# Chunk attention moved ahead of differential attention, in packed steps among the projections

**Profile.** The page is one execution under the profiler, slowest core; times in us unless marked ns, Lnnn a source line. Parts: engine busy times, 40 slices in busy tenths (PEclk is TensorE's granted clock), DMA queues, the critical chain, the costliest instruction groups (busy, mean ns, idle before and its releaser), DMA issues.

```text
span 1223.5 us, 19443 instructions; the slowest of 8 cores (1214.1 to 1223.5 us)
## 1 busy us (share of the span) xinstructions
PE 1078.9 (88%) x6912; PEld 547.3 (45%) x6912; DVE 600.7 (49%) x937; ACT 510.9 (42%) x671; POOL 316.3 (26%) x252
## 2 busy tenths in 40 slices
PE   3999889989887577776899989999999999999994
PEld 1454455555574233333444434444444444444442
DVE  2345226364634744434284656593333333334897
ACT  3453554656565344534546685630131023002442
POOL 3445000000010000000660969492000000000677
PEclk9999998999999667656799999999999999999997
DMA  9904302020476640000300240304314040301123
GB/s 149 197 1 70 70 1 36 1 36 1 62 113 135 131 115 1 1 1 1 104 1 1 32 73 1 49 22 69 43 27 70 1 69 8 62 6 30 69 87 120
DMA packets 40812, 63.14 MB, mean 52 GB/s; under 512 B 2192, under 2 KB 28176, under 8 KB 40720
## 3 DMA queue, kind: packets, MB, share of 16 engines
q0 software_dynamic: 31760, 38.28, 21.3%
q1 hardware_dynamic: 8960, 23.63, 5.7%
HBM read 89.68 MB, written 8.39 MB: 80 GB/s over the span
## 4 chain that ended last, share of the span: by engine, by line
PE 69%; DVE 13%; ACT 8%; issue 7%; DMA 1%; DVEq 1%; POOL 0%; ACTq 0%; POOLq 0%
PE psall L706 57%; PE psall L793 3%; PE psall L918 2%; ACT arena L1015 2%; PE psall L765 2%; ACT arena L1009 2%; PE psall L773 2%; DVE psall L1261 2%; PE psall L712 1%; DMA arena<-x 1%; DVE arena L1301 1%; ACT arena L1040 1%; DVE arena L1170 1%; DVE arena L1387 1%; DVE arena L1171 1%
## 5 line engine op out<-in xcount | busy, mean ns | idle before, releaser
L706 PE MATMUL psall<-arena 128*128 128x512 bf16 (+1 forms) x3584 | 805.6, 384 | 23.5 <-DVE arena L1248 7.6
L706 PEld LDWEIGHTS psall<-arena 128*128 128x128 bf16 x3584 | 350.2, 100 | 442.4 <-issue 73.6
L1073 ACT ACTIVATE arena<-psall 128x1024 f32<-128x1024 f32 x64 | 65.2, 1023 | 300.7 <-PE psall L706 300.1
L1009 ACT ACTIVATE arena<-psall 128x1024 bf16<-128x1024 f32 (+1 forms) x144 | 131.4, 978 | 75.8 <-PE psall L765 75.6
L1362 DVE TENSOR_TENSOR arena<-arena 128x1024 bf16<-128x1024 f32 x64 | 108.1, 1701 | 109.8 <-ACT arena L1073 109.8
L1015 ACT ACTIVATE arena<-psall 128x1024 bf16<-128x1024 f32 (+3 forms) x112 | 75.7, 704 | 90.9 <-DVE psall L1261 60.8
L647 POOL TENSOR_TENSOR arena<-arena 128x1024 f32<-128x1024 f32 x32 | 82.3, 2571 | 64.5 <-ACT arena L1045 64.5
L793 PE MATMUL psall<-arena 128*128 128x129 bf16 x1088 | 81.4, 226 | 15.6 <-DVE arena L1161 11.6
L1387 DVE TENSOR_TENSOR arena<-arena,psall 128x1024 f32<-128x1024 f32 x47 | 57.3, 1219 | 70.8 <-PE psall L706 70.8
L793 PEld LDWEIGHTS psall<-arena 128*128 128x128 bf16 x1088 | 68.7, 101 | 35.2 <-issue 28.6
L649 POOL TENSOR_TENSOR arena<-arena 128x1024 f32<-128x1024 f32 x32 | 79.8, 2493 | 4.9 <-POOL arena L647 0.4
(11 more groups left out here) (119 smaller groups left out, 886.1 us busy)
## 6 DMA issues: line engine op xcount, KB each, us to landing
arena<-x SPq DMA_DIRECT2D x4, 2048.0 KB, 15.6
arena<-w_up POOLq DMA_DIRECT2D x8, 1024.0 KB, 14.4
arena<-w_down POOLq DMA_DIRECT2D x8, 1024.0 KB, 10.9
out<-arena SPq DMA_DIRECT2D x15, 512.0 KB, 2.6
arena<-w_in POOLq DMA_DIRECT2D x6, 1024.0 KB, 11.4
arena<-x POOLq DMA_DIRECT2D x16, 256.0 KB, 19.5
arena<-lnp SPq DMA_DIRECT2D x3, 1024.0 KB, 10.2
arena<-arena SPq DMA_DIRECT2D x32, 64.0 KB, 6.0
```

The source lines that it names most:

```text
L706: i = e.matmul(out, lhs, rhs, start=n == 0, stop=n == len(pairs) - 1)
L1009: empties(e.activation(p[:, :, 0:w], pspair(b)[:, :, 0:w], AF.Exp, scale=0.125), it)
L1073: empties(e.activation(rl[n % 2].rearrange("p (t n) -> p t n", t=2), pspair(b), AF.Relu), it)
```

**Timings so far.**

- time, median of 3 runs: 1227.02 us (1226.44 to 1328.71)
- profiled execution: 1225.08 us
- span of its slowest core: 1223.5 us
- TensorE matmul busy: 1078.9 us (88%)
- VectorE busy: 600.7 us (49%)
- ScalarE busy: 510.9 us (42%)
- GpSimd busy: 316.3 us (26%)
- mean granted TensorE clock, slowest core: 0.929

**Computes.**

```python
def layer(x, mem):                                    # x: 2048 x 1024 per core
    qa, ka, va, qb, kb, vb = split(x @ w_in)           # six blocks of 512 columns
    # (A) 4 heads, each with two q/k pairs of 64 (after rope) and a value of 128;
    #     a query of chunk c (64 tokens) sees every key of chunks 0..c
    p  = softmax(where(k_chunk <= q_chunk, rope(qa) @ rope(ka).T / 8, -inf))
    ya = rms_norm((p[0] - lam * p[1]) @ va) * g * (1 - lambda_init)
    # (B) 8 heads of 64; a query sees its own chunk and the 8 chunks before it
    yb = softmax(qb @ kb_band.T / 8 + rel_bias[clip(q - k, -128, 128)]) @ vb_band
    x  = LN(alpha * x + concat(ya, yb) @ w_o)
    s  = softmax((x @ w_mq) @ (mem @ w_mk).T / 16)     # 4 heads of 256, 256 memory tokens
    x  = LN(alpha * x + (s @ (mem @ w_mv)) @ w_mo)
    return LN(alpha * x + square(relu(x @ w_up)) @ w_down)
```

**Change tried.** Chunk attention now comes first. Its key tiles are packed into 72 steps that, but for the group of the first 512 queries, each fill 512 score columns for each head of the pair; a step has one exponential. Ahead of it stand only the turning of the first half of x, the first chunk values and the chunk queries and keys of the first 512 tokens; everything else of the input projection, the rotary steps included, is now fill among the 72 chunk steps. Differential attention follows with its blocks in rising order and with the memory products and half of the output projection as fills. The last blocks' normalisations (`rs`, `nm`, `dt`) move in among the first units of cross attention. The order of the weight loads and the places of the buffers follow suit.

```diff
-DIFF_SEQ = [7, 0, 6, 1, 5, 2, 4, 3]
+DIFF_SEQ = list(range(8))
 DIFF_UNITS = [("d", g, h, i) for p in range(4) for h in range(4) for g in DIFF_SEQ[2 * p:2 * p + 2]
               for i in [g] + list(range(g))]
 
 
-def chunk_kts(G):
+def chunk_steps(G):
 
     if G == 0:
-        return [0, 3, 1, 2]
-    return [kt for n in range(4) for kt in (4 * G - 4 + n, 4 * G + n)]
+        return [(0,), (1, 3), (2,)]
+    return [(4 * G - 2, 4 * G - 4), (4 * G,), (4 * G - 1,), (4 * G - 3, 4 * G + 2), (4 * G + 1, 4 * G + 3)]
 
 
 def chunk_geom(G, kt):
...
     return max(0, q0 - 128 * kt), min(640, q0 + 512 - 128 * kt)
 
 
-CHUNK_UNITS = [("c", G, hp, kt) for G in range(NG) for hp in range(4) for kt in chunk_kts(G)]
-ATT = DIFF_UNITS + CHUNK_UNITS
-N_DIFF = len(DIFF_UNITS)
-
-ROPE = [(4 * half + c, G) for G in range(NG) for half in range(2) for c in range(4)]
-MASKED = [m for m in range(len(ATT)) if (ATT[m][1] == ATT[m][3] if m < N_DIFF else chunk_geom(ATT[m][1], ATT[m][3])[1] > 576)]
-BIASED = [m for m in range(N_DIFF, len(ATT)) if chunk_geom(ATT[m][1], ATT[m][3])[0] < 256]
+CHUNK_UNITS = [("c", G, hp, kts) for G in range(NG) for hp in range(4) for kts in chunk_steps(G)]
+ATT = CHUNK_UNITS + DIFF_UNITS
+N_CHUNK = len(CHUNK_UNITS)
...
+def segments(m):
+
+    out, at = [], 0
+    for kt in ATT[m][3]:
+        j0, j1 = chunk_geom(ATT[m][1], kt)
+        out.append((kt, at, j0, j1))
+        at += j1 - j0
+    return out
...
+    o += tokens(0)[:4] + [("sin",)] + tokens(0)[4:] + [("xld", t) for t in range(8, 12)] + [("lam", 1)]
+    o += tokens(1) + [("xld", t) for t in range(12, 16)]
+    return o + [("qk", c, 0) for c in range(8, 12)] + [("bt",)] + [("qk", c, 0) for c in range(12, 16)]
...
 def fill_order():
 
-    d = [(("vb", t), 1.72, 0) for t in range(3, NT)]
-    for c in range(8, 16):
-        d += [(("qk", c, G), 1.72, 0) for G in range(NG)]
-    d += [(("mtr", mt), 0.45, 0) for mt in range(2)]
+    def heads(c0, G):
+        return [(("qk", c, G), 1.73, 0) for c in range(c0, c0 + 4)]
+
+    def tokens(G):
+        return [f for t in range(4 * G, 4 * G + 4) for f in ((("xtr", t), 0.5, 0), (("vb", t), 1.73, 0))]
+
+    c = heads(8, 1) + heads(12, 1) + tokens(2) + heads(8, 2) + tokens(3) + heads(12, 2) + heads(8, 3) + heads(12, 3)
+    va = [(("va", t), 1.73, 0) for t in range(NT)]
+    c += va[:8]
+    va = va[8:]
+    for G in range(NG):
+        for n, f in enumerate(heads(0, G) + heads(4, G)):
+            c.append(f)
+            if va and n % 2:
+                c.append(va.pop(0))
+            c.append((("rot",) + f[0][1:], 0.22, 0))
+    c.append((("mld",), 0.0, 0))
+
+    d = [(("mtr", mt), 0.45, N_CHUNK + 5) for mt in range(2)]
     d += [(("km", i), 1.76, 0) for i in range(4)] + [(("vt", i), 1.76, 0) for i in range(4)]
     for h in range(4):
         d += [(("wqt", 2 * h + i), 0.45, 0) for i in range(2)] + [(("kp", h, i), 0.44, 0) for i in range(4)]
-    d += [(("vp", 0, h, mt), 0.44, 0) for h in range(4) for mt in range(2)]
-    c = [(("vp", 1, h, mt), 0.44, 0) for h in range(4) for mt in range(2)]
+    d += [(("vp", half, h, mt), 0.44, 0) for half in range(2) for h in range(4) for mt in range(2)]
     for G in range(2):
-        behind = max(m for m in range(N_DIFF, len(ATT)) if ATT[m][1] == G) + 5
+        behind = max(m for m in range(N_CHUNK, len(ATT)) if ATT[m][1] == 2 * G + 1) + 10
         wo = [(("wh", t, half), 1.75, behind) for t in range(4 * G, 4 * G + 4) for half in range(2)]
         if G == 0:
-            c += wo + [(("ln", 0, 0), 0.0, 0)] + [(("xn", 0, t), 1.0, 0) for t in range(4)]
+            d += wo + [(("ln", 0, 0), 0.0, 0)] + [(("xn", 0, t), 1.0, 0) for t in range(4)]
         else:
-            c += wo[:4] + [(("tr", 0, 0, half), 1.0, 0) for half in range(2)] + wo[4:]
-    return d, c
+            d += wo[:4] + [(("tr", 0, 0, half), 1.0, 0) for half in range(2)] + wo[4:]
+    return c, d
 
 
...
     fills = fill_order()
-    rates = [sum(f[1] for f in fills[0]) / sum(share(m) for m in range(N_DIFF)),
-             sum(f[1] for f in fills[1]) / sum(share(m) for m in range(N_DIFF + 16, len(ATT)))]
+    rates = [sum(f[1] for f in fills[0]) / sum(share(m) for m in range(N_CHUNK)),
+             sum(f[1] for f in fills[1]) / sum(share(m) for m in range(N_CHUNK, len(ATT)))]
...
         if m + 2 < len(ATT):
+            fill(m, 1.0)
             o.extend([("A", m + 2), ("A", m + 3)])
...
-    for m in sorted(later):
-        o.extend(later[m])
-    return o + [f[0] for f in fills[1]]
-
...
+    first = scores(0, wo[8:9], cast(0, 1) + wo[9:10] + affine(0, 1) + wo[10:12])
+    for after, unit in zip((("S", 0, 1), ("S", 0, 1), ("z", 0, 0), ("z", 0, 1), ("z", 0, 2), ("z", 0, 2)), last_blocks):
+        n = first.index(after) + 1
+        while first[n][0] in ("rs", "nm", "dt"):
+            n += 1
+        first.insert(n, unit)
...
-        pieces = [("c", w_in_d, off) for off in (1024, 0, 512, 2560, 1536, 2048)]
+        pieces = [("c", w_in_d, off) for off in (2560, 1536, 2048, 1024, 0, 512)]
...
-                        G, hp, kt = g, h, i
-                        j0, j1 = chunk_geom(G, kt)
-                        for t in range(2):
-                            rows = slice(t * 64, t * 64 + 64)
-                            j = e.matmul(PS[b + t][:, 0:j1 - j0], QKT[rows, 12 + hp, kt * 128:(kt + 1) * 128],
-                                         QKT[rows, 8 + hp, 128 * kt + j0:128 * kt + j1], start=True, stop=True)
+                        G, hp = g, h
+                        for kt, at_, j0, j1 in segments(m):
+                            for t in range(2):
+                                rows = slice(t * 64, t * 64 + 64)
+                                j = e.matmul(PS[b + t][:, at_:at_ + j1 - j0], QKT[rows, 12 + hp, kt * 128:(kt + 1) * 128],
+                                             QKT[rows, 8 + hp, 128 * kt + j0:128 * kt + j1], start=True, stop=True)
                     done(j, it)
...
-                    if m < N_DIFF:
+                    if m >= N_CHUNK:
                         w = 384 if ATT[m][1] == ATT[m][3] else 512
-                        empties(e.activation(p[:, :, 0:w], pspair(b)[:, :, 0:w], AF.Exp, scale=0.125), it)
                     else:
-                        j0, j1 = chunk_geom(ATT[m][1], ATT[m][3])
-                        w = j1 - j0
-                        if m in BIASED:
-                            e.wait_ge(s_bias, BIASED.index(m) + 1)
-                        empties(e.activation(p[:, :, 0:w], pspair(b)[:, :, 0:w], AF.Exp, scale=0.125), it)
+                        w = sum(j1 - j0 for _, _, j0, j1 in segments(m))
+                        if biases(m):
+                            e.wait_ge(s_bias, up_to(m, biases))
+                    empties(e.activation(p[:, :, 0:w], pspair(b)[:, :, 0:w], AF.Exp, scale=0.125), it)
```

More of the change, by code:

```diff
@@ L80, in tokens @@
     def tokens(G):
[L81 to L97, removed]
@@ L142, in fill @@
     def fill(m, part):
-        f = fills[0] if m < N_DIFF else fills[1]
+        f = fills[0] if m < N_CHUNK else fills[1]
         while f and f[0][2] <= m and owed[0] > part * f[0][1]:
+            if f[0][0][0] == "rot" and o[-1][0] == "qk":
+                break
             unit, us, _ = f.pop(0)
@@ L178, in attention_order, with cross_order @@
         values(m + 1)
-    for m in sorted(later):
-        o.extend(later[m])
-    return o + [f[0] for f in fills[1]]
-def cross_order():
+    return o + [f[0] for f in fills[1]], [u for m in sorted(later) for u in later[m]]
+def cross_order(last_blocks):
     o = []
@@ L240 @@
 NORM3 = ["d" if t % 2 == 0 else "p" for t in range(12)] + ["p", "d", "p", "v"]
-ORDER = projection_order() + [("att",)] + attention_order() + [("pairs",)] + cross_order() + mlp_order()
+attention, last_blocks = attention_order()
+ORDER = projection_order() + [("att",)] + attention + [("pairs",)] + cross_order(last_blocks) + mlp_order()
+ROPE = [u[1:] for u in ORDER if u[0] == "rot"]
 BANK_OF = {f"b{i}": (i,) for i in range(8)}
@@ L297, in weight_tables @@
         slot[k] = cycle[(k - 16) % 5]
[L298 to L299 removed]
+    first, last = {}, {}
+    for u in ORDER:
+        if u[0] == "qk":
+            first.setdefault(u[1] // 4, u)
+            last[u[1] // 4] = u
+    opening = {0: ("vb", 0), 1: first[2], 2: first[3], 3: ("va", 0), 4: first[0], 5: first[1], 6: ("km", 0), 7: ("km", 2),
                8: ("vt", 0), 9: ("vt", 2), 10: ("wqt", 0), 11: ("wqt", 4), 12: ("vp", 0, 0, 0), 13: ("vp", 1, 0, 0),
                14: ("wh", 0, 0), 15: ("wh", 0, 1)}
[L302 removed]
+    closing = {0: ("vb", 15), 1: last[2], 2: last[3], 3: ("va", 15), 4: last[0], 5: last[1], 6: ("km", 1), 7: ("km", 3),
                8: ("vt", 1), 9: ("vt", 3), 10: ("wqt", 3), 11: ("wqt", 7), 12: ("vp", 0, 3, 1), 13: ("vp", 1, 3, 1),
@@ L418, in build_program @@
         m_r5 = top[0]
-        at(m_vb)
+        at(m_va)
         xb = [bf16(1024) for _ in range(8)]
[L421 to L425, removed]
         at(m_r5)
@@ L430, in build_program @@
```

(89 more changed lines are left out.)

86 lines of the change are left out of this document (43 added, 43 removed).

**Estimate beforehand.** TensorE was taken to bound the kernel except in the chunk stage, where it waits for VectorE's bias and ScalarE's exponential. The sum was 1227 - 95 + 15 = 1147, said as 1145 us, between 1105 and 1195.

**Effect.** Slower: a run takes 3.8% more time than it did.

The kernel became slower. Its time is 1282.32 us (median of 4 runs, 1271.4 to 1318.41), against 1236.68 us for the kernel before in the same comparison; the ratio is 1.0375, 95% interval 1.0327 to 1.0423. Both kernels have some slower executions, in which the cores of one die run at a lower clock (in that of 1318.41 us cores 0 to 3 had 0.893 to 0.914, and cores 4 to 7 0.945 to 0.952); the ratio leaves these out, and so goes by 1271 to 1274 us and about 1226 us and not by the two medians. The profiled execution took 1274.07 us, with a span of 1272.5 us on its slowest core. That is 49 us more than the 1223.5 us of before.

The account below looks back on a forecast made before the run.

Parts of the forecast that it names:

- What bounds the kernel: Whole kernel: TensorE bounds it except in the chunk stage, 380 to 600 us, busy 155 of 220 us at clock 0.68.
- one density for all: Chunk stage: 105 us of full-clock work at the differential stage's density of 0.85 take 125 us instead of 220, gaining 95.
- What is given back: Differential stage: keeps about 70 of 106 us of fills; 223 us at density 0.85, 247 at 0.77; 15 us lost.
- the forecast's own row for a stretch without fills: Old differential stage, 350 to 380 us, where fills ran out: TensorE busy 23 of 30 us at full clock.
- The way to the other side: Chunk stage: bias and rotary work on VectorE stall steps, 530 us instead of 300, kernel near 1375 us; chance 0.06 slower.

**Why the prediction was wrong.**

The forecast was 1145 us, between 1105 and 1195, and so a gain; measured was a loss of 3.75%, 1274 us in the profiled execution.

**Main cause.** The rotary step takes a projection of the differential queries or keys through four engines: ScalarE casts it, VectorE multiplies it by the cosine, TensorE permutes the cast copy, VectorE multiplies that by the sine, and GpSimd adds the two. The 32 steps were moved from the opening, where only projections stood around them, to between the chunk steps. In the opening each permutation stood behind the next projection, and the units took turns on eight PSUM banks. Among the chunk steps each permutation stood ahead of the next projection of queries or keys, mostly one or two units behind its own, and all fills shared two banks. There TensorE had to sit through cast, cosine product and permutation, and then through the sum on GpSimd, since the mask of the next chunk step was queued behind that sum. From 200 to 360 us TensorE did 100 us of full-clock work (busy time times granted clock) in 160 us, a density of 0.62. With the rotary steps left out the kernel stood at 0.9979 of the time before instead of 1.0375. With all of them kept, but the bank freed by the cast, each permutation one projection later and six rotary sums moved behind a mask, it stood at 1.0040. So nearly the whole loss against the kernel before was the order of these units and a bank. The steps' work is not free even so: left out, they ended the chunk stage 81 us earlier, and put in better order 44 us earlier.

That explains the loss, and not the whole miss. With this order mended the chunk stage took 250 us, a density of 0.80 (206.22 us busy at 0.97) where 0.85 was forecast, and the kernel still only broke even. What is missing then is in the differential stage above all, which took 271 us in either order, as long as before the change.

**What bounds the kernel: right as a description.** The old chunk stage was poorly used: 155 of 220 us busy at a clock of 0.68. Packed steps among plain projections did cover their waits: from 80 to 200 us TensorE reached 0.82 of full use, and 0.87 over the whole stage without the rotary steps.

**The step that failed: one density for all.** Density here is full-clock work over time. The sum took the chunk stage's 105 us of full-clock work at the 0.85 that differential attention had with its old fills, and gained 95 us. That figure belonged to a stage whose fills were projections and memory products with nothing behind them but a copy. Fills with a chain across four engines gave 0.62 from 200 to 360 us, and 0.70 over the stage (221.87 us busy at 0.93 in 295 us). At 0.85 the stage would have taken 243 us: 52 us of the miss. The projections of the opening came from a place where they had lost nothing: from 40 to 120 us TensorE was busy 79.22 of 80 us at full clock, and the sum counted their move as free. The opening gave up 73 us of work; at 0.85 instead of 0.99 that is some 12 us, an estimate from those rows.

**What is given back: right in kind, nearly four times too small.** 15 us were taken as lost in the differential stage for its thinner fills, though the forecast's own row for a stretch without fills, 23 of 30 us, already gave 24. The stage did 181 us of full-clock work, which at 0.85 would have taken 213 us, and took 271: 58 us. In fact it did not get shorter at all, though 44 us of work had left it (before: 231.86 us busy at 0.97 in 268 us). The clock fell to 0.88 and TensorE's idle time rose from 36 to 65 us; its waits for the combination on VectorE, which empties the one pair of PSUM banks of the values, rose from 11.6 to 25.7 us. No wait of TensorE is listed over 5.1 us in this stage, and stretches of 5 us from 400 to 440 us read clocks between 0.65 and 1.00; what moved the clock there no run shows.

What holds that stage is only partly settled. Long blocks put first did not help: with them it took 278 us against 266 from first to last values, and the kernel 1.0487 of the time before. Nor is it free time throughout: 28 us of matmuls added there cost some 17 us. So 44 us of fills fewer should have been worth some 27 us at that rate, and were worth nothing. Which of the remaining changes, later fills that wait for the memory tokens, or the combination that no fill covers, took that, no run separates.

**The way to the other side** was named as bias and rotary work on VectorE stalling the chunk steps with the clock falling to 0.68, ending at 1375 us. The rotary step was the cause. But VectorE was busy for only 61 of those 160 us, the clock stayed at 0.91, and the delay came from waits between engines that each go through the list in its order: from 200 to 370 us 14.7 us for the mask, 10.7 for the cast, 11.7 and 8.5 for the cosine product. Its price went by 255 us of work in the stage, and the stage held 206: the 105 us had included the output projection's fills, which the change moved to the differential stage, and the ends of the neighbouring stages. Its chance of 0.06 was too low: the rotary step appears in the list of fills, and its chain was there to be counted.

**Smaller terms that the sum did not have.** In the opening the bias table is loaded behind the angle tables; VectorE waits 13.5 us for it, and TensorE 11.4 us before the first scores. Behind the last values and the fills that follow them TensorE waits 9.1 us for the last blocks' normalisation, and the rest of the kernel is 8 us longer than before. None of these was tried alone. With the 52 us of the chunk stage, 58 less 15 us in the differential stage and the 12 us of the opening's work, 11 and 8 us make 126 of the 127 us between the sum's 1147 us and 1274 us. This is an account by stages, and the terms were not measured apart.

**What to carry to other kernels.**

Work that fills the waits of another stage has to be judged by what stands behind it, not by its matmul time: here a projection that one copy empties was a good fill (a density of 0.82 from 80 to 200 us), and one that passes through four engines brought its own waits and put them in front of what was queued behind on each engine (0.62 from 200 to 360 us). Put at least the next projection between a step of such a chain and the step that needs its result (the wait for the cast fell from 13.8 to 2.1 us), free its bank at the first read (the chunk stage ended 16 us earlier), and put short work that the critical stage waits for (a mask of 0.14 us) ahead of long work that nobody waits for yet (a sum of 1.26 us); that brought another 17 us. And a density read from one stage holds for that mix of work; it should not be carried to another.

**What the runs showed of the hardware that was not expected.**

With the rotary steps left out, the profiled core 0 had a granted clock of 0.81 from 600 to 720 us, though its matmul time was 118.86 of those 120 us; core 7 of the same execution had 1.00 from 600 to 680 us. The 0.81 was steady: every stretch of 5 us from 595 to 725 us reads 0.81, and the 290 matmuls of 512 columns from 600 to 680 us took 77.4 us, against 74.8 us for 341 of them on core 7: 0.267 us each against 0.219, a ratio of 0.82. Core 1 read 0.81 there too, cores 2 to 7 read 1.00 from 600 to 680 us. Before it, from 480 to 600 us, core 0 had been busy for 93.58 of 120 us at 0.88, and core 7 for 93.40 at 0.89. So the work before does not tell the two apart, and no run tells what held the clock of two cores there.
